# One stream for the expert stages of both layers, with the attention in pieces between its products, and three V rows of sixteen on VectorE

**Profile.** The page is one execution under the profiler, slowest core; times in us unless marked ns, Lnnn a source line. Parts: engine busy times, 40 slices in busy tenths (PEclk is TensorE's granted clock), DMA queues, the critical chain, the costliest instruction groups (busy, mean ns, idle before and its releaser), DMA issues.

```text
span 3890.5 us, 29570 instructions
## 1 busy us (share of the span) xinstructions
PE 3033.1 (78%) x8245; PEld 1363.4 (35%) x8245; DVE 2337.9 (60%) x5312; ACT 919.8 (24%) x2138; POOL 2227.8 (57%) x2313
## 2 busy tenths in 40 slices
PE   1476999978687887877788857787887887878776
PEld 1454444334233333322344333233333332424222
DVE  7935666666566666665343237666666666666663
ACT  2211222222222222222123112222222222222221
POOL 2004776677576767676300007766776767677774
PEclk9788999999899999999999978999999999999999
DMA  2366999999999999999700019999999999999997
GB/s 50 33 160 215 407 409 408 370 408 409 406 409 405 405 407 400 407 402 399 282 1 0 13 58 396 408 408 409 408 408 405 403 408 406 402 402 408 403 408 281
DMA packets 371988, 1286.56 MB, mean 331 GB/s; under 512 B 39709, under 2 KB 52509, under 8 KB 370717
## 3 DMA queue, kind: packets, MB, share of 16 engines
q0 software_dynamic: 331776, 1208.11, 78.8%
q1 hardware_dynamic: 40052, 76.59, 6.7%
HBM read 1280.18 MB, written 4.82 MB: 330 GB/s over the span
## 4 chain that ended last, share of the span: by engine, by line
DMA 33%; PE 26%; POOL 20%; issue 11%; DVE 6%; ACT 2%; SPq 1%; DVEq 0%; ACTq 0%; POOLq 0%
DMA arena<-in_peer_u,eid 18%; DMA arena<-in_peer_v,eid 14%; PE ps L1480 12%; POOL arena L1705 10%; POOL arena L1692 10%; PE ps L1423 3%; PE ps L1451 2%; PE ps L1533 2%; PE ps L1549 2%; DVE arena L484 1%; DVE arena L794 1%; DVE arena L764 1%; PE ps L1583 1%; DVE arena L561 1%; PE ps L1561 1%
## 5 line engine op out<-in xcount | busy, mean ns | idle before, releaser
L1480 PE MATMUL ps<-arena 128*128 128x512 f32 x4608 | 2247.5, 615 | 553.9 <-DMA arena<-in_peer_v,eid 421.8
L764 DVE CUSTOM_DVE_ANT_0 arena<-arena,ps 128x1024 f32<-128x1024 f32 x1058 | 1291.2, 1220 | 1011.6 <-DMA arena<-in_peer_u,eid 997.7
L1692 POOL DMA_INDIRECT arena<-in_peer_u,eid x1152 | 1102.8, 957 | 939.3 <-DVE eid L749 570.7
L1480 PEld LDWEIGHTS ps<-arena 128*128 128x128 f32 x4608 | 816.7, 192 | 1814.4 <-issue 1179.2
L1705 POOL DMA_INDIRECT arena<-in_peer_v,eid x1152 | 1089.7, 946 | 574.0 <-PE ps L1480 315.2
L1165 ACT ACTIVATE arena<-ident,av 128x128 f32<-128x128 f32 x1024 | 385.6, 397 | 1185.3 <-PE ps L1480 1097.5
L1451 PE MATMUL ps<-arena 128*128 128x320 f32 (+2 forms) x1088 | 293.3, 398 | 11.0 <-ACT arena L1123 4.4
L1451 PEld LDWEIGHTS ps<-arena 128*128 128x128 f32 x1088 | 200.8, 194 | 150.5 <-issue 118.7
L764 DVE CUSTOM_DVE_ANT_0 arena<-arena 128x1024 f32<-128x1024 f32 x94 | 114.9, 1223 | 77.4 <-DMA arena<-in_peer_u,eid 77.3
L1423 PE MATMUL ps<-arena 128*128 128x512 f32 (+1 forms) x320 | 157.1, 604 | 5.0 <-DMA arena<-in_w_glu 5.0
L1136 ACT COPY arena<-ps 128x256 f32<-128x256 f32 x72 | 26.8, 372 | 416.4 <-PE ps L1465 413.4
(11 more groups left out here) (200 smaller groups left out, 1788.7 us busy)
## 6 DMA issues: line engine op xcount, KB each, us to landing
arena<-in_peer_wq SPq DMA_DIRECT2D x16, 2048.0 KB, 18.8
arena<-in_peer_u,eid POOLq DMA_INDIRECT x1152, 12.3
arena<-in_peer_v,eid POOLq DMA_INDIRECT x1152, 12.2
arena<-in_w_glu SPq DMA_DIRECT2D x2, 4096.0 KB, 13.2
arena<-kern SPq DMA_DIRECT2D x8, 512.0 KB, 22.7
arena<-in_keys SPq DMA_DIRECT2D x16, 256.0 KB, 20.5
arena<-in_w_q SPq DMA_DIRECT2D x1, 4096.0 KB, 39.3
arena<-in_w_o SPq DMA_DIRECT2D x1, 4096.0 KB, 12.8
```

The lines of the kernel that those rows point to most:

```text
L764: dve.tensor_tensor_reduce(UROWS[:, g % RING, :], UROWS[:, g % RING, :], x, 1.0, 0.0, ALU.mult, ALU.add, hp[:, j % 2, k:k + 1]).then_inc(d ...
L1480: mm = pe.matmul(ps[:, half, :], DIAG[:, (PE_DONE[j] + i) % 4, :], VROWS[:, g % RING, half * 512:(half + 1) * 512], start=(s.first and i = ...
L1692: pool.indirect_dma_start(UROWS[:, g % RING, :], None, tab_u, bass.IndirectOffsetOnAxis(ap=eid[:, j % 4, k:k + 1], axis=0))\
```

**Timings so far.**

- median of three runs: 3890.16 us
- profiled execution: 3892.27 us
- its span, first to last instruction: 3890.5 us
- PE / VectorE / ScalarE / GpSimd busy: 78% / 60% / 24% / 57%
- granted TensorE clock, mean: 0.954
- DMA moved: 1286.56 MB, 331 GB/s over the span

**Task.**

```
q = rmsnorm(h, norm_mix[1]) @ w_q ;  k, v = rmsnorm(h, norm_kv) @ w_kv
h = h + softmax(mask(q k^T * scale), sink) v @ w_o
```

```
hpre[k] = dot(x, u_tab[eid[k]])              k = 0..15
h      += sum_k gelu(hpre[k]) * softmax_weight[k] * v_tab[eid[k]]
```

**Change tried.**

`all_slots` now forms one stream of 72 slots on every engine: the two `attention()` calls, the second `route_first` and the boundary between the layers are gone, and `slots()` runs once. The attention is cut into pieces that a planner places into rows of slots 16 to 50. `Plan.task` gives each task (a product or a transpose of some PE pieces) one of two PSUM banks, 6 and 7 in turn, and puts its pieces on TensorE into the next rows that have room: one piece in a row, two in a row whose product VectorE has taken, none in rows that carry queries. ScalarE empties the bank three rows later (`by_scalar`), or VectorE two rows later (`by_vector`); each task on TensorE first waits until the task before it in its bank has been emptied. There are 154 tasks. The attention itself changes form: one normalised copy of a tile without gain (the square and the scaling on ScalarE), the gains multiplied into the weights by ScalarE, queries made already transposed, masks added into the buffer that held the query weight; therefore w_q and w_o are both loaded twice into the one buffer `W`. Layer 1's tiles are normalised in slots 30, 31, 48, 50 and 51, and the queries of tiles 3 and 4 for heads 24 and 25 are made late, in slots 51 and 52.

Beside this, rows 5, 9 and 15 of each unpacked slot from 2 to 50 (45 slots) are no longer TensorE products: `add_row` multiplies the V row with its weight and adds it to H on VectorE (one scalar_tensor_tensor of 128x1024, all in SBUF), and the V buffer is freed by that.

The diff, cut to its core:

```diff
-DVE_ROWS = ()
+DVE_ROWS = (5, 9, 15)
+SHARED = range(2, 51)
...
-        self.dve_rows = () if self.packed else DVE_ROWS
+        self.dve_rows = DVE_ROWS if number in SHARED and not self.packed else ()
...
-NORM_IN = {10: 2, 11: 3, 12: 4, 46: 7, 47: 8, 48: 9}
+NORM_IN = {10: 2, 11: 3, 12: 4, 30: 5, 31: 6, 48: 7, 50: 8, 51: 9}
...
+class Plan:
+    def room(self, at):
+        j, k = divmod(at, TOPK)
+        if j in TURNED_IN and j not in (49, 50):
+            free = k not in QUERY_AT
+        else:
+            free = k % 2 == 1 or not SLOT[j - 1].packed and j not in LATE_IN
+        return free * (1 + (k in SLOT[j - 1].dve_rows))
+
+    def task(self, name, pieces, earliest=0):
+        self.bank[name] = len(self.bank) % 2, len(self.bank) // 2
+        self.at = max(self.at, earliest)
+        for i in range(pieces):
+            while len(self.tensor.get(divmod(self.at, TOPK), ())) >= self.room(self.at):
+                self.at += 1
+            self.put(self.tensor, self.at, name + (i,))
+        return self.at
+
+    def by_scalar(self, name, pieces, earliest=0):
+        return self.put(self.scalar, self.task(name, pieces, earliest) + 3, name)
+
+    def by_vector(self, name, pieces, earliest=0):
+        return self.put(self.vector, self.task(name, pieces, earliest) + 2, name)
...
+    for i in range(QPK):
+        turned = plan.by_scalar(("q", group, i), 4)
...
+    for t in tiles:
+        for r in range(4):
+            wait = plan.by_scalar(("pv", t, r), 2 if t else 1)
+    loaded = wait + 11
...
+def output_steps(plan, tiles, earliest):
+    return [[plan.by_vector(("wo", t, b), KT, earliest) for b in range(2)][1] for t in tiles]
...
             load_pair(4)
+            sp.dma_start(W, wqa).then_inc(wqa_in, 16)
...
             load_pair(7)
+            for r in (2, 3):
+                await_filled(sp, ("pv", 1, r))
+            sp.dma_start(W, wo).then_inc(wo_in, 16)
+            for b in range(2):
+                await_filled(sp, ("wo", 1, b))
+            sp.dma_start(W, wqa).then_inc(wqa_in, 16)
+            load_pair(8)
+            load_pair(9)
...
+            for r in (2, 3):
+                await_filled(sp, ("pv", 3, r))
+            sp.dma_start(W, wo).then_inc(wo_in, 16)
+            load_pair(12)
+            await_both(sp, "wo", FULL)
...
+            load_pair(13)
...
+                for step in PLAN.vector.get((j, k), ()):
+                    attend(*step)
...
+            def begin(task, piece):
+                bank, before = PLAN.bank[task]
+                if piece == 0 and before:
+                    pe.wait_ge(emptied[bank], before)
+                return 6 + bank
...
+            def slots():
+                for j in range(SLOTS):
                     for k in range(TOPK):
-                        if j % PER_LAYER:
+                        if j:
                             add_product(j - 1, k)
                         beside(j, k)
...
-            slots(0)
-            attention()
...
-            slots(1)
+            slots()
```

More of the change, by code:

```diff
@@ L114, in all_slots @@
                 for tile in (2 * group, 2 * group + 1):
-                    out += [Slot(layer, group, pair, tile, i) for i in range(2)]
+                    out += [Slot(len(out) + i, layer, group, pair, tile, i) for i in range(2)]
                 if group:
-                    out.append(Slot(layer, group, pair, FULL, 0))
+                    out.append(Slot(len(out), layer, group, pair, FULL, 0))
     return out
@@ new lines, in turn_rows, with norm_steps, softmax_steps @@
+def turn_rows(plan, name, n, earliest):
+    for half in range(2):
+        done = plan.by_scalar((name, n, half), 2, earliest)
+    return done
+def norm_steps(plan, tile, slot):
+    at = TOPK * slot + 1
+    plan.put(plan.scalar, at, ("square", tile))
+    plan.put(plan.vector, at + 2, ("mean", tile))
+    plan.put(plan.scalar, at + 3, ("root", tile))
+    plan.put(plan.vector, at + 5, ("refine", tile))
+    plan.put(plan.scalar, at + 7, ("shrink", tile))
+    return at + 9
+def softmax_steps(plan, name, tile, steps, peak, free):
+    start = max(peak + 2, free)
+    for n, i in enumerate(steps):
+        plan.put(plan.scalar, start + n, (name + "exp", tile, i))
+    total = plan.put(plan.vector, start + len(steps) + 1, (name + "sum", tile, steps[0] // 4))
+    return start + len(steps), {i: plan.put(plan.scalar, total + 2 + n, (name + "scale", tile, i))
+                                for n, i in enumerate(steps)}
@@ new lines, in copy_weighed_sample @@
+            def copy_weighed_sample(half):
+                task = "sv", half
+                await_filled(act, task)
+                for a in range(KVH):
+                    rows = slice(a * HD, a * HD + HD)
+                    out = QT[rows, :, 2 * P:2 * P + LAST].rearrange("p i (b s) -> p i b s", s=STEPS)
+                    last = act.copy(out[:, :, 4 * half:4 * half + 4],
+                                    ps[rows, bank_of(task), :].rearrange("p (b a i s) -> p a i b s", b=4, a=2, s=STEPS)[:, a])
+                last.then_inc(emptied_by(task), 1)
@@ new lines, in keys_values @@
+            def keys_values(t, piece):
+                task = "kv", t
+                bank = begin(task, piece)
+                if piece == 0:
+                    await_both(pe, "ax", t)
+                    pe.wait_ge(wkv_scaled, KT)
+                for k in (2 * piece, 2 * piece + 1):
+                    mm = pe.matmul(ps[0:tokens(t), bank, 0:2 * P], turned_x(t)[:, k, columns(t)], WKV[:, k, :],
+                                   start=(k == 0), stop=(k == KT - 1))
+                end(mm, task, piece == 3)
@@ new lines, in weigh_values @@
+            def weigh_values(t, r, piece):
+                task = "pv", t, r
+                bank = begin(task, piece)
+                if piece == 0:
+                    for i in (2 * r, 2 * r + 1):
+                        await_emptied(pe, ("pt", t, i))
+                    await_emptied(pe, ("kv", t))
+                h = halves_of(t)[piece]
+                mm = pe.matmul(ps[:, bank, :], VT[:, t - 1 + h, :], PROBS[:, t % 2, :, h, 2 * r:2 * r + 2, :],
+                               start=(piece == 0), stop=(h == 1))
+                end(mm, task, h == 1)
@@ new lines, in output @@
+            def output(t, b, i):
+                task = "wo", t, b
+                bank = begin(task, i)
+                n = tokens(t)
+                if i == 0:
+                    if t == FULL:
+                        await_both(pe, "sv")
+                    else:
+                        for r in range(4):
+                            await_emptied(pe, ("pv", t, r))
+                    pe.wait_ge(wo_in, 16 * (1 + (t > 1)))
+                mm = pe.matmul(ps[0:n, bank, :], QT[:, i, columns(t)], W[:, i, b * 512:(b + 1) * 512],
+                               start=(i == 0), stop=(i == QPK - 1))
+                end(mm, task, i == QPK - 1)
```

1061 lines of the change are left out of this document (608 added, 453 removed).

**Effect.** Run time went down by 9.6%.

The changed kernel takes 3514.1 us (median of four runs, 3512.88 to 3520.37) against 3890.93 in the runs of the kernel before beside it (3885.67 to 3894.01): a ratio of 0.9036, 95% interval 0.902 to 0.9052. That is 13 us under the forecast of 3527 and inside its range. The profiled execution took 3512.88 us, its span 3511.1.

The account below looks back on a forecast made before the run. Transfers bound the expert stages and a chain of compute the attention between; with the gap filled, bytes set the end. 3499 + 8 (TensorE) + 3 (queues) + 17 (GpSimd) = 3527 us, range 3470 to 3630.

Parts of the forecast that it names:

- Part 1: Between the expert stages: attention fills the gap; 1262.9 MB at 405 GB/s set the end, 3499 us without other cost.
- Part 2: TensorE, slots 2 to 50: total load unchanged, but slots 39, 40 and 49 exceed the DMA's 41.0 us, +8 us.
- Part 3: VectorE: 135 adds at 1.28 us, 173 us, plus 55 us of attention steps; waits behind adds costed at nothing.
- Part 4: ScalarE: some 185 us more over 40 slots, costed at nothing because diagonals are made up to four rows ahead.
- If the cover goes, PE's next product waits for a diagonal: ScalarE's warning sign: without diagonals made up to four rows ahead, TensorE waits for them; no size given.
- Part 5: SP queue: second loads of query and output weights stand behind waits, a few us late, twice, +3 us.
- Part 6: GpSimd gather issues: adds hold them 0.5 us each, more than the room in some 33 slots, +17 us.
- the page's inference: GpSimd: the Trainium skill infers two-SBUF-input VectorE operations don't stall descriptor generation; hold term zero, sum 3510 us.
- the 17 by the row: GpSimd: hold term of 17 us, taken from profile rows of the same operation and shape, longest issue 1.84 us.
- GpSimd as the bound: Rival at the gather issues: each add holds one issue for nearly its length, about 3590 us; chance 0.12.
- Stalls between pieces: Rival in the attention slots: 154 tasks wait for two PSUM banks; at 2.0 us each, about 3620; chance 0.12.
- It joined: Opposite of a rival at slot 36: late expert numbers keep part of the 412 us gap; chance 0.02.

Follow-up runs that it names:

- E6: Changed kernel with router pairs 5 to 12 loading one eighth of their query weights, 14.7 MB fewer: 3479.76 us, ratio 0.8948.
- E2: Changed kernel with all V-row products back on TensorE, every attention piece in its place: 3525.07 us, ratio 0.9055.
- E7: Changed kernel with query pieces doing one product of two and output tasks two of eight; tasks, copies, waits and bytes stay: 3517.07 us, ratio 0.9044.
- E3: Changed kernel with a planner rule keeping a PSUM bank closed until the row after a ScalarE copy that falls into the next slot: 3515.73 us, ratio 0.9028.
- E8: Kernel of E5 with ScalarE doing bank-emptying copies ahead of the exponentials and scalings of the same row: 3513.86 us, ratio 0.904.
- E1: Kernel before, without the stream, with only V rows 5, 9 and 15 of the 45 unpacked slots added on VectorE: 3887.56 us, ratio 0.999.
- E4: Changed kernel with six V rows more on VectorE in each of 15 unpacked slots from 53 to 70, 90 more adds: 3521.8 us, ratio 0.9049.
- E5: Changed kernel with V rows 5, 9 and 15 on VectorE in only 23 of the 45 slots, pieces in place: 3515.88 us, ratio 0.9042.

**Why the prediction was right.**

- **Part 1, the gap and the bytes: right, and shown.** 1262.9 MB forecast and 1262.89 moved; E6 prices a byte at what the rate says; E2 puts 366 of the 377 us on the stream, the attention's new form included. Head 316.2 against 313.1, fill 20.8 against 20.3, tail 43.8 and 43.8.
- **Part 2, PE: the mechanism right, the price not found.** Slots 39 and 40 do lie low (3.7 us against the plateau) and 49 doesn't, 50 and 51 do in its place. But E7 takes PE's work away and wins nothing, and slot 50 stays low without it, so the +8 can't be charged to PE's load as it was; where the load is really over, in E2, it costs 11 us. The rate in slots 2 to 9 rose as forecast (398 to 406).
- **Part 3, VectorE: the adds right, one wait not foreseen.** 135 adds of 1.285 us; waits in front of attention pieces for VectorE's masks come to 6.2 us in all. But PE's products wait for VectorE's `flush` 81.6 us in all (37 times), against 40.7 (36 times) in E2 without the adds. Whether this costs anything at the end no run shows.
- **Part 4, ScalarE costed at nothing: the step that failed.** "It makes diagonals up to four rows ahead" is true, but it doesn't cover what stands behind a slot's end: the last dot, the gelu and two table loads hold up the copy that empties a bank, and, when the bank is out of the way as in E3, the diagonal itself. "If the cover goes, PE's next product waits for a diagonal" named the right sign. In slots 23 and 44 PE stood for 6.5 and 6.2 us, and these slots lost 6.3 and 5.4 us against the plateau. At the end of the kernel it cost less than that: E3 and E8 shorten these waits (in slot 44 from 6.2 us to 3.4 and 1.7), and the time moves by no more than its spread. What takes the win back there (PE full in the next slots in E8) was seen and not settled.
- **Part 5, queues: right in kind, +3 not found.** w_o landed 24.9 us after issue and w_q 32.4, sooner than the 38 and 39.3 allowed for.
- **Part 6, GpSimd: the hold right, its price mis-sized.** An add lengthens the issues by 0.53 us, as forecast (E1; 0.37 in E4), and some slots with adds (13 and 14, 32 to 34) go at 391 to 400 GB/s where E5 shows 407 to 409 without them; others with three adds come near the plateau (slot 6, 407). The term was +17; slots 13 and 14 and 32 to 34 lose 6.7 together, and E4's 0.03 to 0.09 us for each add would be 4 to 12 for 135. Taking 66 adds out (E5) moved the time by nothing that can be measured. So the slots speak against zero, the value by the page's inference, and nothing reaches the 17 by the row; the size at the end stays open below that.
- **The rivals.** GpSimd as the bound: not here, though single slots look like it. Stalls between pieces: 0.15 us a task where 2.0 was the price; a bank is emptied two or three rows after its task, and PE makes products meanwhile. It joined: no hole around slot 36.

The sum, 3499 with nothing added, was met to within 15 us by 3514, so the terms beside the bytes were forecast at 28 and came to 15 or 16. They don't add, as far as E3, E5, E7 and E8 show: what one slot wins another loses in part, while the bytes stay. That the sum came within 13 us of the median is in part luck, since errors of opposite sign met: PE's 8 and the queues' 3 were not found and GpSimd's 17 was too large, while the 11.7 us that slots 23 and 44 lost to ScalarE were not in the sum at all.

**What to carry to other kernels.**

When a stretch of compute leaves the DMA idle and the rest of the kernel is paced by bytes, add up the bytes of the merged stream first: head, bytes over the rate that the stages show, tail gave the time within half a percent here. Then look at what stands behind a slot's end on the engine that is least busy on average: here a short copy queued behind the last dot, the gelu and two table loads stopped the busiest engine for 6 us, although ScalarE was busy in only 26% of the span. Work taken off an engine that didn't set the pace won nothing here (E7), and a change to a single slot is to be judged by the whole stream, since the next slots took much of the win back.

**What the runs showed of the hardware that was not expected.**

The granted TensorE clock (here a share of its 2.4 GHz level) fell where PE had less to do: 0.967 over the kernel in E2 (products 612 ns), 0.942 in the changed kernel (631), 0.929 in E7 (638; over all runs of these two kernels 0.935 to 0.942 and 0.929 to 0.935); in E4's last stage 0.89 for 0.99, with PE busy in 530.6 us of 781 in place of 627.8. Of some 90 us of work left out in E7, 25 came back in the products in this way. Here it cost nothing, as PE didn't set the pace. Where PE does, less might be saved than the count of instructions says; no run here shows it.
